# A conditioned encoder layer on one core: the shift and scale of its first norm as columns ahead of the attention, the other rows of the modulation on VectorE during the dilated steps

## Chip, cores and metric

One core of one Trainium2 chip runs the whole layer. The metric is the device time of one execution, in microseconds. The engines are TensorE (PE in the views, PEld its weight loads), VectorE (DVE), ScalarE (ACT), GpSimd (POOL) and SyncE (SP), whose queue here issues the loads and stores. Each has its own instruction stream; they meet at semaphores.

## What is computed

The reference is an encoder layer whose two norms are shifted and scaled by a vector made from a conditioning input c. Cut to what the change touches:

```python
cs = jax.nn.silu(c)
mod = cs @ w_ada[l] + b_ada[l]
sh1, sc1, gt1, sh2, sc2, gt2 = jnp.split(mod, N_MOD, axis=-1)
h = rms_norm(x, g_mix[l]) * (1.0 + sc1[:, None]) + sh1[:, None]
x = x + gt1[:, None] * token_mixer(h, positions, w_in[l], ...)
h = rms_norm(x, g_ffn[l]) * (1.0 + sc2[:, None]) + sh2[:, None]
x = x + gt2[:, None] * hier_moe(h, w_group[l], ...)
return rms_norm(x, g_final)
```

x is 2048 x 1024, c is 1 x 1024, w_ada is 1024 x 6144 (24 MB of float32). The token mixer begins with a projection of h, a dilated attention with strides 1, 4 and 16 (four heads each) and a windowed attention. Only sh1 and sc1 are needed before it; gt1, sh2, sc2 and gt2 are used from the output projection on.

## The kernel before

**Modulation.** The six rows are computed in 12 chunks of 512 columns (mod_chunk, lines 1630 to 1644). The weights of a chunk come in two halves of 1 MB in a ring of four buffers, wada (ada_half, line 453). For each of 8 blocks of 128 rows, TensorE holds one column of silu(c) and moves the 128 x 512 weights (line 1638); a matmul adds the bias row (line 1644). VectorE copies the row out of PSUM, with the gain for rows 1 and 4 (take_row, lines 1175 to 1190), and SP stores rows 4 and later of these copies to DRAM (row_out, line 461). After chunk 4 TensorE turns the first four copies (row 0, the shift, and row 1, the scale) into columns A1 and B1, by matmuls of a 1 x 128 piece with a 1 x 1 one (line 1661).

**First norm.** x comes in four rounds of four tiles of 128 rows. ScalarE sums the squares (squares, line 853) and takes the root, VectorE makes mean and reciprocal (row_stats, lines 1194 and 1197), ScalarE scales each row tile into xn (scale_row, line 860), TensorE turns it in eight transposes into PSUM (turn_first, line 1651), and VectorE writes hT = A1 * turned + B1 in eight instructions (take_tile, line 1204). Two tiles follow each of the chunks 4 to 11. Beside it the 16 pieces of the first pass's weights come in, ScalarE rounds them (w_hi, line 845) and GpSimd subtracts (w_lo, line 731).

**Steps.** The projection takes 8 passes of 16 tiles, 128 steps, in four groups of 32: strides 1, 4, 16, and the windowed attention. Every engine runs the same `schedule` (lines 391 to 418), which calls its own `step(T, ...)`. Step T works on four tiles at once: it projects tile T, rotates and turns tile T-1, scores tile T-2 and finishes tile T-3. A group has 4 steps in line, then a loop of two steps an iteration, then 2 in line. In a step of the dilated groups TensorE issues 12 matmuls of the projection, waits for the rotated queries and keys, turns them (line 1687), 6 more matmuls, the transposes of the probabilities (line 1704), the scores (line 1718), 6 matmuls, and the product with v (line 1737). VectorE rotates (lines 1251 to 1255), copies q and k out (1269 to 1272), adds the mask, takes the maximum and its negative (1290 to 1301) and copies the output row (1314); its next instruction is the rotation of the next step. ScalarE rounds the next tile into h_hi (line 839) and the next weight piece, GpSimd subtracts both (h_lo line 724, w_lo line 731), SP stores the output row (line 515) and loads a weight piece (line 467).

Of the kernel before, what the change touches and what calls it, by code (L numbers as in the profile page):

```python
# [5 lines left out]
F32 = mybir.dt.float32  # L6
# [10 lines left out]
P = 128  # L17
# [25 lines left out]
NORM_FROM = 4  # L43
assert 2 * (N_MOD * D // CHUNK - NORM_FROM) == TT
# [64 lines left out]
def body(nc, A, out, ctx):  # L109
# [26 lines left out]
    ones_row = keep("ones_row", [1, 2])  # L136
# [30 lines left out]
    v_dil = m2("v_dil", [P, TT + 1, P])  # L167
    kT_swa = m2("kT_swa", [P, SEQ + 2 * P])
# [16 lines left out]
    c_sil = m0("c_sil", [P, KD])
    bias_rows = m0("bias_rows", [MOD_CHUNKS, CHUNK])
    gain = m0("gain", [1, D])
    mod_row = [m0(f"mod_row{r}", [1, CHUNK]) for r in range(4)]
# [201 lines left out]

    def schedule(eng, step):
# [12 lines left out]
        for g in range(4):  # L404
            T0 = g * TILES_PER_GROUP
            for T in range(T0, T0 + 4):
                straight(T)
            end = T0 + TILES_PER_GROUP - 2
            if g < 3:
# [34 lines left out]
    def _(sp):  # L444
# [1525 lines left out]
```

## Time and profile before

| | |
|---|---|
| median of 3 runs | 3067.68 us (3066.09 to 3070.32) |
| the profiled execution | 3061.92 us |
| its span, first to last instruction | 3059.7 us |
| mean granted clock of TensorE | 0.954 |
| PE busy, share of the span | 2762.8 us, 90% |
| DVE | 1735.5 us, 57% |
| ACT | 1502.2 us, 49% |
| POOL | 817.3 us, 27% |

Times in the rows further down are microseconds from the start of that span. A row of a timeline gives start, duration, engine, line, operation, output and inputs; x8 is eight such instructions merged, and what stands in brackets is idle time of the engine just before, with what ended it. Matmuls overlap, so a group's duration is a little longer than the distance to the next. The granted clock is a share of 2.4 GHz.

### The profile page before, as it was taken

To read this page: it belongs to the slowest core of one execution; us is meant where nothing else is said; L and a number is where in the kernel's file an instruction comes from. 1 tells how busy PE (TensorE), PEld (TensorE's weight loads), DVE (VectorE), ACT (ScalarE), POOL (GpSimd) and SP (SyncE) were. 2 spreads that over 40 slices of the span, in tenths; PEclk is the share of its full clock that TensorE was granted. 3 is DMA by queue.
4 is the path that set the end of the run, shared out by engine and by line. 5 is a ranking of instruction groups with operands and counts; after the bars stand their busy time and mean duration, and the time that the engine had idled before them with its cause. 6 is when DMAs were issued, how large, how long until landed. Compare 5 with 4: busy or idle time off the path is not lost.

```text
span 3059.7 us, 49933 instructions
## 1 busy us (share of the span) xinstructions
PE 2762.8 (90%) x14228; PEld 2320.1 (76%) x14229; DVE 1735.5 (57%) x3141; ACT 1502.2 (49%) x2615; POOL 817.3 (27%) x617
## 2 busy tenths in 40 slices
PE   8899999999999996899999799759999999999960
PEld 2399999999888875788888588647777787877740
DVE  3555655566667666545441244476765635375859
ACT  2455666667544443444432222246655634375744
POOL 1244444554322112244434111101111111111110
PEclk9999999999999998899999899869999999999985
DMA  7500000000000002443433344358976835486978
GB/s 263 202 24 25 27 23 25 25 24 25 22 19 16 10 11 64 133 138 129 138 121 113 137 165 161 128 196 309 345 273 249 302 144 219 140 329 235 366 285 339
DMA packets 195890, 451.19 MB, mean 147 GB/s; under 512 B 39959, under 2 KB 91159, under 8 KB 193773
## 3 DMA queue, kind: packets, MB, share of 16 engines
q1 hardware_dynamic: 176812, 389.46, 36.1%
q0 software_dynamic: 14400, 52.44, 4.5%
q10 hardware_dynamic: 4608, 8.39, 0.7%
q8 instruction: 41, 0.67, 0.1%
q14 instruction: 29, 0.23, 0.0%
HBM read 380.01 MB, written 70.21 MB: 147 GB/s over the span
## 4 chain that ended last, share of the span: by engine, by line
PE 72%; DVE 9%; issue 8%; DMA 6%; ACT 3%; DVEq 1%; POOL 1%; SPq 1%; ACTq 0%; POOLq 0%
PE bank L1672 14%; PE bank L1887 13%; PE bank L1771 5%; PE bank L1815 4%; DMA sb_w_in<-in_w_gate_up 3%; PE S_ps L1898 3%; PE E_ps L1898 3%; PE O_ps L1737 3%; PE S_ps L1771 3%; PE S_ps L1718 3%; PE E_ps L1771 3%; PE S_ps L1720 3%; PE bank L1638 2%; PE E_ps L1704 2%; PE S_ps L1815 1%
## 5 line engine op out<-in xcount | busy, mean ns | idle before, releaser
L1887 PE MATMUL bank<-sb_gu,sb_x_hiT 128*128 (+1 forms) x1568 | 500.5, 401 | 16.7 <-DVE sb_x_loT L1542 16.7
L724 POOL TENSOR_TENSOR sb_h_lo<-sb_hT,sb_h_hi 128x1024 fp32r<-128x1024 f32 x128 | 336.9, 2632 | 611.1 <-ACT sb_h_hi L839 611.1
L1672 PE MATMUL bank<-sb_w_hi,sb_h_hi 128*128 (+1 forms) x1024 | 402.0, 393 | 15.4 <-issue 9.0
L1887 PEld LDWEIGHTS bank<-sb_gu,sb_x_hiT 128*128 128x128 f32 x1568 | 297.7, 192 | 82.5 <-issue 17.7
L1672 PE MATMUL bank<-sb_w_hi,sb_h_lo 128*128 (+1 forms) x1024 | 344.7, 337 | 0.0
L1672 PE MATMUL bank<-sb_w_lo,sb_h_hi 128*128 (+1 forms) x1024 | 343.9, 336 | 0.0
L1528 DVE TENSOR_TENSOR sb_gu<-sb_w_in,sb_gu 128x1024 f32 (+1 forms) x256 | 303.4, 1223 | 60.0 <-ACT sb_gu L1069 55.7
L1069 ACT ACTIVATE sb_gu<-sb_w_in 128x1024 f32 (+1 forms) x256 | 262.8, 1057 | 129.5 <-DMA sb_w_in<-in_w_gate_up 114.8
L1887 PE MATMUL bank<-sb_gu,sb_x_loT 128*128 (+1 forms) x784 | 312.0, 398 | 0.0
L763 POOL TENSOR_TENSOR sb_g_lo<-sb_g_raw,sb_g_hi 128x1408 fp32r<-128x1408 f32 x64 | 212.5, 3341 | 338.1 <-ACT sb_g_hi L944 338.1
L1672 PEld LDWEIGHTS bank<-sb_w_hi,sb_h_hi 128*128 128x128 f32 x1024 | 193.9, 189 | 31.1 <-issue 19.1
L910 ACT ACTIVATE sb_eT<-E_ps 128x512 f32<-128x512 f32 (+1 forms) x160 | 108.5, 678 | 203.9 <-PE E_ps L1704 203.9
L919 ACT ACTIVATE sb_e_sb<-sb_e_sb,sb_o_row 128x256 f32<-128x256 f32 (+1 forms) x320 | 173.6, 545 | 61.1 <-DVE sb_snk L1306 57.0
L1672 PEld LDWEIGHTS bank<-sb_w_lo,sb_h_hi 128*128 128x128 f32 x1024 | 194.4, 190 | 10.4
L839 ACT ACTIVATE sb_h_hi<-sb_hT 128x1024 fp32r (+1 forms) x128 | 195.8, 1530 | 12.9 <-DVE sb_hT L1204 11.8
L1672 PEld LDWEIGHTS bank<-sb_w_hi,sb_h_lo 128*128 128x128 f32 x1024 | 193.0, 188 | 0.0
L1887 PEld LDWEIGHTS bank<-sb_gu,sb_x_loT 128*128 128x128 f32 x784 | 150.3, 192 | 34.1
L803 POOL COPY sb_gi<-sb_gather_idx 128x1 int32 (+1 forms) x51 | 15.6, 305 | 568.3 <-PE S_ps L1877 524.3
L1290 DVE TENSOR_TENSOR sb_e_sb<-S_ps,sb_mask_dil 128x512 f32<-128x512 f32 x96 | 66.4, 692 | 153.3 <-PE S_ps L1718 153.3
L1537 DVE TENSOR_TENSOR sb_dn_lo<-sb_w_in,sb_dn_hi 128x1024 fp32r<-128x1024 f32 x128 | 148.2, 1221 | 7.9 <-ACT sb_dn_hi L1083 7.9
L887 ACT ACTIVATE sb_qk_raw<-bank 128x256 f32<-128x256 f32 (+1 forms) x128 | 51.0, 398 | 173.2 <-PE bank L1672 173.2
L1295 DVE TENSOR_REDUCE sb_mx<-sb_e_sb 128x2 f32<-128x512 f32 (+1 forms) x160 | 126.6, 791 | 7.7
(346 smaller groups left out, 6106.5 us busy)
## 6 DMA issues: line engine op xcount, KB each, us to landing
sb_w_in<-in_w_gate_up SPq DMA_DIRECT2D x256, 512.0 KB, 5.3
sb_w_in<-in_w_expert_down SPq DMA_DIRECT2D x128, 512.0 KB, 5.5
sb_g_raw<-in_w_gb SPq DMA_DIRECT2D x64, 704.0 KB, 4.1
sb_wada<-in_w_ada SPq DMA_DIRECT2D x24, 1024.0 KB, 7.7
sb_yp<-y_d SPq DMA_DIRECT2D x16, 1024.0 KB, 6.7
sb_w_raw<-in_w_qkv SPq DMA_DIRECT2D x128, 96.0 KB, 2.0
sb_x_round<-in_x SPq DMA_DIRECT2D x4, 2048.0 KB, 12.6
mT_d<-sb_mg ACTq DMA_DIRECT2D x32, 256.0 KB, 2.1
```

Source lines behind the costliest of these rows:

```text
L724: nc.gpsimd.tensor_tensor(h_lo[c][:], tile_src(g, T), h_hi[c][:].bitcast(F32), ALU.subtract).then_inc(sem("h_lo_ready"), 1)
L763: nc.gpsimd.tensor_tensor(g_lo[c][:, cols], g_raw[j][:], g_hi[c][:, cols].bitcast(F32), ALU.subtract).then_inc(sem("g_lo_ready"), 1)
L839: nc.scalar.activation(h_hi[c][:], hT[:, :, ds(tok, P, step=dilation(g))], ACT.Copy).then_inc(sem("h_hi_ready"), 1)
L919: last = nc.scalar.activation(e_sb[u][:, h, 0:w], e_sb[u][:, h, 0:w], ACT.Exp, bias=row[:, h, HD:HD + 1], scale=SCALE, accum_out=row[:, h, ...
L1069: nc.scalar.activation(gu[:, ds(gu_row(e, 0, k), 1), :], w_in[slot][:].rearrange("p (a n) -> p a n", a=1), ACT.Copy).then_inc(sem("gu_hi_r ...
L1528: nc.vector.tensor_tensor(gu[:, ds(gu_row(e, 1, k), 1), :], raw, gu[:, ds(gu_row(e, 0, k), 1), :].bitcast(F32), ALU.subtract).then_inc(sem ...
L1537: nc.vector.tensor_tensor(dn_lo[:, k, :], w_in[(KD + k) % RING][:], dn_hi[:, k, :].bitcast(F32), ALU.subtract).then_inc(sem("dn_lo_ready"), 1)
L1672: last = nc.tensor.matmul(bank[c][:, 0:PASS_COLS].rearrange("p (a m) -> p a m", a=1), x[c][:, k, :], w[:, ds(row + k, 1), :], start=(k == ...
L1771: nc.tensor.matmul(PS[4 * c + j][:].rearrange("p (a n) -> p a n", a=1), w[:, col:col + P], x[:, k:k + 1, :], start=(k == 0 and a == 0), st ...
L1815: last = nc.tensor.matmul(PS[2 * c + j][:], x[c][:, k, :], w[:, k, j * 512:(j + 1) * 512], start=(k == 0 and a == 0), stop=(k == KD - 1 an ...
L1887: last = nc.tensor.matmul(PS[j][:].rearrange("p (a n) -> p a n", a=1), x[:, k, :], gu[:, ds(gu_row(e, part, k), 1), j * DE:(j + 1) * DE], ...
L1898: last = nc.tensor.matmul(PS[4 + j][:], x[:, k, :], w[:, k, j * 512:(j + 1) * 512], start=(k == 0 and a == 0), stop=(k == KE - 1 and a == 2))
```

## The change

The first norm's two rows are computed directly as columns: TensorE holds a 128 x 128 block of the weights and moves one column of silu(c) (4 chunks of 32 such matmuls, into 16 columns of PSUM); bias and gain come as columns by DMA, and three VectorE instructions make B1 and A1. The chunks of the four other rows, 64 pieces of 128 x 512 weights, are loaded one per step during steps 0 to 63; VectorE multiplies each by its column of silu(c) and adds it up over 8 pieces, TensorE sums the 128 partitions by one matmul with a column of ones, VectorE adds the bias (and gain), and SP stores the row. Groups 0 and 1 are written in line, without loops. In the first norm GpSimd scales the odd row tiles and ScalarE takes half of each odd turned tile; the first pass's weights come as two loads, and the differences of the first tile go ahead of the clearing of GpSimd's buffers.

```diff
-NORM_FROM = 4
+FIRST_MOD = 4
...
+LATE_CHUNKS = MOD_CHUNKS - FIRST_MOD
+LATE = LATE_CHUNKS * KD
...
+    def late_piece(T):
+        return T if isinstance(T, int) and 0 <= T < LATE else None
+    def late_due(T, after):
+        if isinstance(T, int) and T - after >= KD - 1 and (T - after) % KD == KD - 1 and (T - after) // KD < LATE_CHUNKS:
+            return (T - after) // KD
+        return None
...
-            for T in range(T0, T0 + 4):
+            end = T0 + TILES_PER_GROUP - 2
+            for T in range(T0, end if g < 2 else T0 + 4):
                 straight(T)
...
+        def late_in(m):
+            wait(sp, sem("late_added"), m - 1)
+            j, k = FIRST_MOD + m // KD, m % KD
+            sp.dma_start(late_w[m % 2][:].rearrange("p (a n) -> p a n", a=1), wv[:, k:k + 1, j * CHUNK:(j + 1) * CHUNK]).then_inc(sem(f"late_in{m % 2}"), 16)
...
+        sp.dma_start(bias_col[:], A["b_ada"][0:1, 0:2 * D].rearrange("a (j p) -> p (a j)", p=P), ...
+        sp.dma_start(gain_col[:], A["g_mix"][0:1, :].rearrange("a (j p) -> p (a j)", p=P), ...
+        x_in_round(0)
...
+        for n in range(MOD_HALVES):
+            ada_half(n)
+        x_in_round(1)
+        for h in range(2):
+            rows = slice(h * (KD // 2), (h + 1) * (KD // 2))
+            sp.dma_start(w_first[:, rows, :].rearrange("p (a k) m -> p a k m", a=1), wq[:, 0:1, rows, :]).then_inc(sem(f"w_in{h}"), 16)
         for n in range(TT, TT + 2):
             piece(n, n % 2)
+        x_in_round(2)
+        x_in_round(3)
+        sp.wait_ge(sem("h_all"), TT)
+        sp.wait_ge(sem("h_all_act"), TT // 2)
+        late_in(0)
         def step(T, c, gs, loads):
             g = gs[4]
+            if late_piece(T) is not None and T + 1 < LATE:
+                late_in(T + 1)
+            if late_piece(T) is not None and T % KD == KD // 2:
+                late_offsets_in(T // KD)
+            if late_due(T, 4) is not None:
+                late_out(late_due(T, 4))
...
+        for t in range(1, TT, 2):
+            pool.wait_ge(sem("rstd"), t // ROUND + 1)
+            wait(pool, sem("xT_done"), t - 1)
+            nc.gpsimd.tensor_scalar(xn[1][:], x_round[t // ROUND % 2][:, t % ROUND, :], rstd1[:, t % ROUND:t % ROUND + 1], None, ALU.mult).then_inc(sem("xn_ready1"), 1)
+            if t >= TT // 2:
+                lower_first((t - TT // 2) // 2)
         pool.wait_ge(sem("h_all"), TT)
-        pool.wait_ge(sem("rows_out"), 16 * (MOD_CHUNKS - NORM_FROM))
+        pool.wait_ge(sem("h_all_act"), TT // 2)
+        lower_tile(0, 0, 0)
...
+        for q in range(ROUNDS):
+            squares(q)
...
+            for r in range(0, ROUND, 2):
+                if q > 0:
+                    take_tile(ROUND * (q - 1) + r + 1)
+                scale_row(ROUND * q + r)
+                if q >= 2:
+                    raise_first(2 * (q - 2) + r // 2)
...
+            link(nc.vector.tensor_tensor(B1[:], bank[2][:, 0:KD], bias_col[:, 0:KD], ALU.add))
+            link(nc.vector.tensor_tensor(A1[:], bank[2][:, KD:2 * KD], bias_col[:, KD:2 * KD], ALU.add))
+            link(nc.vector.scalar_tensor_tensor(A1[:], A1[:], 1.0, gain_col[:], ALU.add, ALU.mult))
...
-            for k in range(KD):
+            for k in range(KD // (t % 2 + 1)):
...
+        row_stats(1)
+        take_columns()
+        for t in range(TT):
             take_tile(t)
-            take_tile(t + 1)
-            if t % ROUND == 2 and t + 2 < TT:
-                row_stats(t // ROUND + 1)
+            if t % ROUND == ROUND - 1 and t // ROUND + 2 < ROUNDS:
+                row_stats(t // ROUND + 2)
...
+        def late_add(m):
+            i, k = m // KD, m % KD
+            dve.wait_ge(sem(f"late_in{m % 2}"), 16 * (m // 2 + 1))
+            wait(dve, sem("late_added"), m)
+            acc, w, by = late_sum[i % 2][:], late_w[m % 2][:], c_sil[:, k:k + 1]
+            if k == 0:
+                wait(dve, sem("late_mm"), i - 1)
+                ins = nc.vector.tensor_scalar(acc, w, by, None, ALU.mult)
+            else:
+                ins = nc.vector.scalar_tensor_tensor(acc, w, by, acc, ALU.mult, ALU.add)
+            ins.then_inc(sem("late_added"), 1)
+        def late_take(i):
...
+            ins = nc.vector.tensor_tensor(late_row[:], PS[4][0:1, :], late_bias[:], ALU.add)
+            if j // 2 == 4:
+                link(ins)
+                ins = nc.vector.scalar_tensor_tensor(late_row[:], late_row[:], 1.0, late_gain[:], ALU.add, ALU.mult)
+            ins.then_inc(sem("late_rows"), 1)
...
             if gs[1] == 3 and g2 != 3:
                 rotary(T, 3)
+            if late_piece(T) is not None:
+                late_add(T)
+            if late_due(T, 3) is not None:
+                late_take(late_due(T, 3))
...
+            for h in range(2):
+                n = 2 * j + h
+                pe.wait_ge(sem(f"slot_in{n % 4}"), 16 * (n // 4 + 1))
+            for c in range(CHUNK // P):
+                col = bank[2][:, 4 * j + c:4 * j + c + 1]
+                for k in range(KD):
+                    w = wada[(2 * j + k // (KD // 2)) % 4][:, k % (KD // 2), c * P:(c + 1) * P]
+                    last = nc.tensor.matmul(col, w, c_sil[:, k:k + 1], start=(k == 0), stop=(k == KD - 1))
+            last.then_inc(sem("mod_mm"), 2)
...
+        for j in range(FIRST_MOD):
             mod_chunk(j)
+            if j == 1:
+                turn_first(0)
+                turn_first(1)
+        for t in range(2, TT):
+            turn_first(t)
...
                 project(T, c, g, (0, 1, 2, 3))
+            if late_due(T, 2) is not None:
+                i = late_due(T, 2)
+                pe.wait_ge(sem("late_added"), KD * (i + 1))
+                wait(pe, sem("late_rows"), i)
+                nc.tensor.matmul(PS[4][0:1, :], ones_col[:], late_sum[i % 2][:], start=True, stop=True).then_inc(sem("late_mm"), 1)
```

## Rows read from the trace of the kernel before

**Rows 1.** The chain that ended last, to the first projection: start, us, what

```profile
123.22 6.96 PE bank L1638 x16
...
132.25 5.21 DVE sb_hT L1204 x16
137.46 4.60 issue
142.06 6.84 PE bank L1672 x24
```

**Rows 2.** Windows: stretch, us, busy (x count) by engine, granted clock, DMA share, GB/s

```profile
9.00:13.00 4.00, 4.00 (x9) 0.76 (x8) 0.00 (x0) 0.00 (x0) 3.27 (x6) 1.00 0.68 28
18.00:30.00 12.00, 9.06 (x20) 1.58 (x21) 6.18 (x6) 3.81 (x7) 0.00 (x0) 0.91 1.04 399
55.47:58.58 3.11, 3.11 (x29) 3.11 (x28) 0.00 (x0) 0.00 (x0) 0.00 (x0) 1.00 0.00 0
59.57:63.19 3.62, 3.62 (x18) 3.28 (x18) 2.35 (x8) 1.15 (x1) 0.00 (x0) 0.50 0.23 29
```

**Rows 3.** Timeline of TensorE, first transpose of a step, six of the dilated steps

```profile
169.26 0.27 PE L1687 MATMUL bank<-sb_ident,sb_qk_rot 128*128 128x128 f32 x1
...
368.34 0.27 PE L1687 MATMUL bank<-sb_ident,sb_qk_rot 128*128 128x128 f32 x1
...
374.92 0.27 PE L1687 MATMUL bank<-sb_ident,sb_qk_rot 128*128 128x128 f32 x1
...
402.56 0.27 PE L1687 MATMUL bank<-sb_ident,sb_qk_rot 128*128 128x128 f32 x1
...
409.54 0.27 PE L1687 MATMUL bank<-sb_ident,sb_qk_rot 128*128 128x128 f32 x1
...
575.74 0.27 PE L1687 MATMUL bank<-sb_ident,sb_qk_rot 128*128 128x128 f32 x1
```

**Rows 4.** Timeline of TensorE's weight loads, the second tile turned

```profile
61.13 1.72 PEld L1651 LDWEIGHTS E_ps<-sb_ident,sb_xn 128*128 128x128 f32 x8
```

**Rows 5.** Timeline of VectorE, one tile of the first norm

```profile
73.39 2.64 DVE L1204 TENSOR_SCALAR sb_hT<-S_ps,sb_A,sb_B 128x128 f32<-128x128 f32 x8 [0.42 <-PE S_ps L1651]
```

**Rows 6.** Timeline of ScalarE, the first norm's second round and the first h_hi

```profile
74.23 1.06 ACT L853 ACTIVATE sb_xn<-sb_x_round 128x1024 f32<-128x1024 f32 x1 [9.23 <-issue]
...
78.94 1.28 ACT L855 ACT_TABLE_LOAD   x1
...
80.69 2.19 ACT L860 ACTIVATE sb_xn<-sb_x_round,sb_rstd 128x1024 f32<-128x1024 f32 x2 [0.24 <-DVE sb_rstd L1197]
...
137.48 1.06 ACT L839 ACTIVATE sb_h_hi<-sb_hT 128x1024 fp32r<-128x1024 f32 x1 [11.78 <-DVE sb_hT L1204]
```

**Rows 7.** Timeline of GpSimd, the first two h_lo, and a weight piece in group 1

```profile
139.61 4.68 POOL L724 TENSOR_TENSOR sb_h_lo<-sb_hT,sb_h_hi 128x1024 fp32r<-128x1024 f32 x2
...
365.76 0.61 POOL L731 TENSOR_TENSOR sb_w_lo<-sb_w_raw,sb_w_hi 128x192 fp32r<-128x192 f32 x1
```

**Rows 8.** Groups by form up to 142 us, VectorE: count | busy us, mean ns | idle before

```profile
L1190 DVE COPY sb_mod_row<-bank 1x512 f32<-1x512 f32 x8 | 5.4, 676 | 39.1 <-PE bank L1644 39.1
...
L1225 DVE SCALAR_TENSOR_TENSOR sb_cos_t<-sb_sin_t 128x1536 f32<-128x1536 f32 x1 | 1.8, 1757 | 0.0
...
L1215 DVE TENSOR_SCALAR sb_cos_t<-sb_sin_t 128x1536 f32<-128x1536 f32 x1 | 1.0, 960 | 0.0
```

**Rows 9.** Timeline of VectorE in a step written in line, group 1

```profile
366.39 0.29 DVE L1314 COPY sb_o_row<-O_ps 128x128 f32<-128x128 f32 x1
366.60 0.41 DVE L1251 TENSOR_TENSOR sb_qk_rot<-sb_qk_raw,sb_cos_t 128x256 f32<-128x256 f32 x1
...
367.46 0.42 DVE L1255 TENSOR_TENSOR sb_qk_rot<-sb_qk_rot,sb_qk_tmp 128x256 f32<-128x256 f32 x1
```

**Rows 10.** DMA issues from 142 to 580 us: count, KB each, us to landing

```profile
sb_w_raw<-in_w_qkv SPq DMA_DIRECT2D x64, 96.0 KB, 2.0
```

**Rows 11.** Line 1687: TensorE idle before it (us, times) until

```profile
  DVE sb_qk_rot L1255: 5.2, 18
```

More of the change, by code:

```diff
@@ L180, in body @@
     rden = m2("rden", [P, 2])
+    late_w = [m2(f"late_w{c}", [P, CHUNK]) for c in range(2)]
+    late_sum = [m2(f"late_sum{c}", [P, CHUNK]) for c in range(2)]
+    late_row = m2("late_row", [1, CHUNK])
     assert m2.at <= top_start, (m2.at, top_start)
+    in_swa = Plan(kT_swa_at + P * 4)
+    late_bias = in_swa("late_bias", [1, CHUNK])
+    late_gain = in_swa("late_gain", [1, CHUNK])
     m0 = Plan(first_pass_end)
+    w_first = m0("w_first", [P, KD, PASS_COLS])
     c_col = m0("c_col", [P, KD])
[L185 to L188, printed above, removed]
+    bias_col = m0("bias_col", [P, 2 * KD])
+    gain_col = m0("gain_col", [P, KD])
     wada = [m0(f"wada{r}", [P, KD // 2, CHUNK]) for r in range(4)]
@@ L1195, in row_stats @@
             dve.wait_ge(sem("rms"), q + 1)
-            wait(dve, sem("xn_ready"), ROUND * q)
+            for r in range(2):
+                wait(dve, sem(f"xn_ready{r}"), ROUND // 2 * q)
             nc.vector.reciprocal(rstd1[:], rms1[:]).then_inc(sem("rstd"), 1)
@@ L1631, in mod_chunk @@
         def mod_chunk(j):
-            wait(pe, sem("mod_row"), j - 1)
-            out_row = bank[j % 2][0:1, :]
-            for k in range(KD):
-                n = 2 * j + k // (KD // 2)
-                if k % (KD // 2) == 0:
-                    pe.wait_ge(sem(f"slot_in{n % 4}"), 16 * (n // 4 + 1))
-                last = nc.tensor.matmul(out_row, c_sil[:, k:k + 1], wada[n % 4][:, k % (KD // 2), :], start=(k == 0), stop=False)
-                if k == KD // 2 - 1:
-                    last.then_inc(sem("mod_mm"), 1)
-            if j == 0:
-                pe.wait_ge(sem("g_in"), 32)
-            nc.tensor.matmul(out_row, ident[0:MOD_CHUNKS, j:j + 1], bias_rows[:], start=False, stop=True).then_inc(sem("mod_mm"), 1)
+            for h in range(2):
[7 more added lines that the diff above has]
+            last.then_inc(sem("mod_mm"), 2)
         def turn_first(t):
-            pe.wait_ge(sem("xn_ready"), t + 1)
+            pe.wait_ge(sem(f"xn_ready{t % 2}"), t // 2 + 1)
             wait(pe, sem("h_all"), t - 1)
+            if t % 2 == 1:
+                wait(pe, sem("h_all_act"), t // 2)
             for k in range(KD):
@@ L1652, in turn_first @@
             last.then_inc(sem("xT_done"), 1)
-        for j in range(MOD_CHUNKS):
+        for j in range(FIRST_MOD):
             mod_chunk(j)
-            if j == NORM_FROM:
-                pe.wait_ge(sem("mod_row"), NORM_FROM)
-                for col in range(2 * KD):
-                    row = 2 * (1 - col // KD) + col % KD // 4
-                    last = nc.tensor.matmul(bank[2][:, col:col + 1], mod_row[row][0:1, (col % 4) * P:(col % 4 + 1) * P], ones_row[0:1, 0:1], start=True, stop=True)
-                last.then_inc(sem("cols_mm"), 1)
-            if j >= NORM_FROM:
-                turn_first(2 * (j - NORM_FROM))
-                turn_first(2 * (j - NORM_FROM) + 1)
+            if j == 1:
[3 more added lines that the diff above has]
+            turn_first(t)
         pe.wait_ge(sem("h_all"), TT)
+        pe.wait_ge(sem("h_all_act"), TT // 2)
         def project(T, c, g, ks):
```

149 lines of the change are left out of this document (69 added, 80 removed).

## The prediction

> **What bounds it.** I read the chain of waits up to the first projection first, then the instructions behind it engine by engine, then the dilated steps. The chain says that until the first projection at 142.06 us TensorE sets the pace: each modulation chunk is 6.96 us of matmuls plus a bias matmul, two tiles are turned after it, and VectorE's last two tiles, 5.21 us, and 4.60 us of hand-over follow [rows 1]. Loads are not the limit there, since the queues move 399 GB/s when asked [rows 2]. In the steps TensorE is again the pace: 60 of them, from the first transpose of projection 3 to that of projection 63, take 575.74 - 169.26 = 406.5 us, 6.77 each, but a step written in line takes 6.59 (368.34 to 374.92), and the looped steps of the group with stride 4 take 6.98 (402.56 to 409.54) [rows 3]. So two prices decide: how fast the new way reaches the first projection, and whether a VectorE instruction more per step shows.
>
> **Before the projection.** Removed are eight of the twelve chunks, 56 us of the chain and their bias matmuls, and the 16 one-column matmuls (32 instructions) that make columns. What remains are four chunks, but each now has the weights as the stationary operand: 4 columns x 8 rows = 32 matmuls, two instructions each, 64 loads of 128 columns with one column moving. The kernel before has that kind: line 1661. It ran 28 loads in 3.11 us, 0.111 each, while the granted clock was 1.00 (2.4 GHz), and in the midst of them, after 58.58 us, the clock fell to 0.50 (1.2 GHz); the 16 transposes behind it ran wholly at 0.50 [rows 2], 8 loads in 1.72 us, 0.215 each [rows 4]. A chunk is thus 7.1 us at the upper level and 13.8 at the lower. I take the lower: until the projection the change issues nothing but this kind and transposes, starts from an idle engine, and both kinds stood at 0.50 here. Both ends are kept for the range.
>
> The Trainium skill (TensorE: Matmul & The Clock Gate, LDWEIGHTS) prices a load by its columns alone, P/1.2 ns, 107 ns for 128, at either level; a chunk would be 6.8 us. The loads of rows 4 at 0.50 took 215 ns, so the trace differs and the measurement decides.
>
> Step by step. (1) The first two weight halves. Ahead of them in SP's queue now stand the columns of bias and gain (3,072 elements of 4 B), the first 2 MB of x and the positions. The 4,096 4-byte elements of the positions were most of a 4 us stretch at 28 GB/s [rows 2]; so under 3 us for the new ones (1.5 taken), 5.2 for x and 5.2 for 2 MB of weights at 399 GB/s, some 5.5 for the positions, from a start near 3: 20.5 us. (2) Four chunks, 55.0 us, and tiles 0 and 1 turned between them, 3.4: 78.9. Halves 4 to 7 wait on the chunk two before, but land under the chunk between, and the first pass's weights, now two loads of 768 KB instead of sixteen pieces, follow them with the second x under chunks 2 and 3. (3) Three short VectorE instructions and their signals, 1.3: columns at 80.2 (before, they stood at about 60). (4) Sixteen tiles: VectorE takes all of the even ones, 2.57 us, and half of the odd, 1.28 [rows 5]; ScalarE has the other half. Eight pairs are 31.2 us. At 0.50 an even tile's eight transposes (1.72 and 0.45 of signals) outlast the odd half by 0.8, some six times: 5. (5) New waits on VectorE: the row statistics of rounds 2 and 3 now stand behind tiles 3 and 7, and VectorE's tiles queue behind them. ScalarE can square round 2 only after it scaled row 6, and that waits for tile 4 to be turned, which waits for tile 2 to be taken. From there: transposes 1.72 and signal 0.35, scaling 1.05, four squares 4.7 (74.23 to 78.94), the table 1.28 [rows 6], root, reciprocal and signals 0.7: 9.8, less tile 3's 1.35 that runs beside it, 8.4 us of stop. Round 3 needs no table but has a weight piece and half a tile ahead: 8.2. (6) GpSimd scales the odd rows now. The trace has no such instruction of its; ScalarE's 1.05 for the same row and GpSimd's own 2.34 for two operands (4.68 is two) [rows 6, 7] bound it, and I take the second as the nearer. It and the 128x768 differences (three quarters of 2.34) fit beside VectorE's stops: nothing, and without that cover odd tiles would follow GpSimd at 4.1 us a pair, 0.2 over VectorE's 3.9. (7) h_hi 1.06 [rows 6] and now h_lo at once, 2.34, signals 0.3: 3.7; the clearing of buffers goes behind it, where the first projection's 6.84 us [rows 1] hide it.
>
> Sum: 80.2 + 31.2 + 5 + 8.4 + 8.2 + 3.7 = 136.7 against 142.06: 5.4 us gained, where the removal of two thirds of the weight traffic seems to promise far more.
>
> **In the steps.** Gained: groups 0 and 1 are written in line. The straight steps stand at 6.59 in the trace, even with stride 4, against 6.77 on average. Added each step at VectorE's end: one 128x512 instruction, with the rotation of the next projection behind it, and TensorE's transposes behind that. Its price: a third of the 1,757 ns of the 128x1536 one is 586, the 1x512 row has 676 [rows 8]; instructions overlap by 0.08 (o_row's copy at 366.39 took 0.29, the next stood at 0.21 behind it), so 0.62. The slack: the rotation ends at 367.46 + 0.42 = 367.88, the transposes start at 368.34 [rows 3, 9]: 0.46, of which I count 0.05 for the signal (an estimate). So 0.62 - 0.41 = 0.21 us per step, 6.80; bounds 0.12 and 0.35. The eight first pieces are a plain multiply (128x1536 took 960 ns, a third 320) and fit the slack. 53 x 6.80 + 7 x 6.59 = 406.5: what the straight code gives, the pieces take back.
>
> Then eight times: a matmul of 512 moving columns on TensorE, 0.87 (an eighth of the chunk's 6.96), of which 0.21 falls into the wait for the rotation: 5.3 us. And late_take, 0.62 more ahead of the rotation, plus 0.9 for each of the two rows with a gain: 6.8. Together 12.1.
>
> DMAs of the steps: 64 pieces of 256 KB, 8 rows out, 8 offsets and two gains in, all on SP. A 96 KB piece lands in 2.0 us [rows 10], and a late piece is asked for a step ahead (6.6 us): nothing. SP's new waits ask for what VectorE did a step before, while the store of o_row behind them waits for this step's copy anyway. The store's and weight piece's issue slip by under 1 us, with steps to spare.
>
> Sum: -5.4 + 0 + 12.1 = +6.7 us. The profiled execution took 3061.92; its sum is 3068.6. The median of the runs lies 5.8 above that execution, so the forecast on the median is 3074.4.
>
> **Rivals.** (a) The clock stands at 1.00 under the column matmuls: chunks of 7.1 us. Columns would stand near 56, the tile phase would keep its 52 us with round 1's statistics close behind, first projection near 111, or 105 if the transposes rise too: -31 or -37 and +12, so 3049 or 3043. Faster; it decides as soon as a chunk stays under 10.6 us (four times 3.2 is the way from +6.7 to -6.1). For it: the chunks of before ran at 1.00. Against: what the engine did when it fell to 0.50 was line 1661, the kind that the new chunks are made of. (b) Only the tiles' transposes rise to 1.00: 7.4 less, 3067. Against it the 16 at 0.50. (c) The late work hides elsewhere and steps stand at 6.59: 11 us off and half of the 12.1, about 3057. Against: where TensorE sat idle before the transposes, it was the rotation that it waited for [rows 11]. (d) Steps in line stall on their own code, or late pieces come late, 0.2 us a step: 64 x 0.2 = 13, 3087. Against: the straight steps of rows 3. (e) VectorE's piece and GpSimd's subtractions hold each other up, 0.6 a step and more. The last of them ends at 366.37, VectorE's piece would start at 366.60 [rows 7, 9]: close, so I count it within (d). (f) A load costs the same at both levels: 64 x 0.111, the time of (a). Against: rows 4.
>
> The Trainium skill (SBUF — State Buffer, SBUF: two separate sides) says that a VectorE instruction with two SBUF inputs and a GpSimd one that reads SBUF shut each other out for a whole instruction; that is (e)'s mechanism, and no row here has the two at once. Rule (f) is the one quoted from the skill above.
>
> **Numbers.** Forecast 0.64, its own range 3065 to 3084 (slack 0.12 to 0.35 a step is -5 to +7; first landing 2 us either way). (a) 0.13, (b) 0.09, (c) 0.04, (d) with (e) 0.08, (f) 0.02. What a measurement of this kernel can tell is about 0.2%, 6.1 us; the forecast's +6.7 lies on that edge. Slower: half of the forecast, (d), a little of (b): 0.41. Same: 0.37. Faster: (a), (f), (c), the tails of (b) and the forecast: 0.22. The range 3046 to 3088 reaches to the upper time of (a) and to (d); it leaves out the lower time of (a) and what lies past (d).
>
> **What would show it.** Right: TensorE's granted clock 0.50 through its column matmuls, 64 in 13.7 us; two stops of 8 us on VectorE after tiles 3 and 7; first projection at 134 to 139 us; steps at 6.8 with TensorE waiting on the rotation, and steps 9, 17, ... some 0.7 longer. Wrong: chunks at 7 us; VectorE's piece in idle time with steps at 6.6; gaps on TensorE marked as issue in the line-written steps.

## The result, and the profile after

The changed kernel takes 3089.37 us (median of 4 runs, 3087.64 to 3090.75) against 3066.89 for the kernel before in the same comparison: ratio 1.0073, 95% interval 1.0057 to 1.0089. That is 22.5 us slower; the forecast was 3074.4, its range ended at 3088. The profiled execution has a span of 3086.5 us against 3059.7, 26.8 more; the stretches below are taken from these two executions.

Ahead of the attention the forecast held. The chain of waits of the changed kernel (start, us, what), which answers to [rows 1]:

```profile
75.00 5.99 PE bank L1723 x28
81.72 2.65 DVE sb_hT L1265 x8
...
92.36 1.14 ACT sb_sq L904 x2
...
98.76 2.54 DVE sb_hT L1265 x8
...
133.52 1.06 ACT sb_h_hi L890
134.74 2.35 POOL sb_h_lo L766
137.33 6.12 PE bank L1750 x24
```

TensorE's timeline has the first two chunks as one row, 13.7 us a chunk:

```profile
22.92 27.44 PE L1723 MATMUL bank<-sb_c_sil,sb_wada 128*128 128x1 f32 x128 [22.92 <-DMA sb_wada<-in_w_ada]
```

TensorE's column matmuls end at 81.0, VectorE's tiles begin at 81.72, the chain passes through ScalarE's squares where VectorE's statistics queue behind tile 3, and the first projection begins at 137.33 instead of 142.06: 4.7 us gained, 5.4 forecast.

The loss is in the steps. From the first transpose of projection 2 to that of projection 64 the kernel before took 582.33 - 162.21 = 420.1 us; the changed one takes 607.59 - 156.84 = 450.8, 30.6 more. The two rows of the kernel before:

```profile
162.21 0.33 PE L1687 MATMUL bank<-sb_ident,sb_qk_rot 128*128 128x128 f32 x1 [0.29 <-DVE sb_qk_rot L1255]
...
582.33 0.27 PE L1687 MATMUL bank<-sb_ident,sb_qk_rot 128*128 128x128 f32 x1
```

The timeline of the changed kernel, chosen rows of VectorE, GpSimd and TensorE put together in order of time; L1321 is the multiply-add of a late piece, L1330 the row with bias (late_take), L1309 the last addition of the rotation, L766 GpSimd's subtraction, L1765 the summing matmul, L1770 the first transpose of a step. It answers to [rows 3, 9]:

```profile
156.84 0.33 PE L1770 MATMUL bank<-sb_ident,sb_qk_rot 128*128 128x128 f32 x1 [0.43 <-DVE sb_qk_rot L1309]
...
198.28 1.02 PE L1765 MATMUL S_ps<-sb_late_sum,sb_ones_col 128*1 128x512 f32 x2
199.23 0.33 PE L1770 MATMUL bank<-sb_ident,sb_qk_rot 128*128 128x128 f32 x1
...
203.96 0.29 DVE L1393 COPY sb_o_row<-O_ps 128x128 f32<-128x128 f32 x1 [0.27 <-PE O_ps L1820]
204.17 0.74 DVE L1321 SCALAR_TENSOR_TENSOR sb_late_sum<-sb_late_w,sb_c_sil,sb_late_sum 128x512 f32<-128x512 f32 x1
204.83 0.42 DVE L1305 TENSOR_TENSOR sb_qk_rot<-sb_qk_raw,sb_cos_t 128x256 f32<-128x256 f32 x1
...
205.69 0.42 DVE L1309 TENSOR_TENSOR sb_qk_rot<-sb_qk_rot,sb_qk_tmp 128x256 f32<-128x256 f32 x1
206.09 2.38 POOL L766 TENSOR_TENSOR sb_h_lo<-sb_hT,sb_h_hi 128x1024 fp32r<-128x1024 f32 x1 [4.80 <-ACT sb_h_hi L890]
206.17 0.33 PE L1770 MATMUL bank<-sb_ident,sb_qk_rot 128*128 128x128 f32 x1
...
211.09 0.74 DVE L1321 SCALAR_TENSOR_TENSOR sb_late_sum<-sb_late_w,sb_c_sil,sb_late_sum 128x512 f32<-128x512 f32 x1
211.75 0.67 DVE L1330 TENSOR_TENSOR sb_late_row<-S_ps,sb_late_bias 1x512 f32<-1x512 f32 x1
...
213.00 2.36 POOL L766 TENSOR_TENSOR sb_h_lo<-sb_hT,sb_h_hi 128x1024 fp32r<-128x1024 f32 x1 [3.98 <-ACT sb_h_hi L890]
213.19 2.45 DVE L1309 TENSOR_TENSOR sb_qk_rot<-sb_qk_rot,sb_qk_tmp 128x256 f32<-128x256 f32 x1
215.69 0.33 PE L1770 MATMUL bank<-sb_ident,sb_qk_rot 128*128 128x128 f32 x1 [2.71 <-DVE sb_qk_rot L1309]
...
224.22 0.33 PE L1770 MATMUL bank<-sb_ident,sb_qk_rot 128*128 128x128 f32 x1
...
607.59 0.33 PE L1770 MATMUL bank<-sb_ident,sb_qk_rot 128*128 128x128 f32 x1
```

Four things are to be read here, each from one transpose to the next (steps not shown are from the same view).

- A common step is 6.92 (199.23 to 206.17 is 6.94). The late piece holds VectorE for 0.66 (204.17 to 204.83) ahead of the rotation, and the step is 0.33 longer than the 6.59 of a step in line.
- The eight steps with a summing matmul take 7.70: TensorE gives it 0.95 (198.28 to 199.23) and gets none of it back.
- Three of the steps with a late_take, all in group 0, take 9.53 (206.17 to 215.69). The row pushes the rotation back by 0.6, so its last addition is issued at 213.19, 0.19 after GpSimd's subtraction has begun. It takes 2.45 instead of 0.42 in all three of these steps, and ends 0.28 behind the subtraction (215.64, 215.36); in the step before, the addition began 0.40 ahead of the subtraction. The steps with a take in group 1 are 7.50, with a gain 8.22: there ScalarE's h_hi is longer (2.04 against 1.05) and the subtraction begins later, behind the addition.
- Behind two of those three stops the next step takes 8.5 (215.69 to 224.22).

Why the next step is long is in the windows (stretch, us, busy (x count) of PE, PEld, DVE, ACT, POOL, granted clock, DMA share, GB/s), for the stretch behind the stop and the one after it:

```profile
215.70:219.50 3.80, 3.80 (x15) 3.52 (x16) 0.87 (x3) 0.60 (x1) 0.39 (x1) 0.55 0.00 0
219.50:223.00 3.50, 3.50 (x24) 3.45 (x23) 2.53 (x6) 1.80 (x7) 0.00 (x0) 1.00 0.02 5
```

After TensorE stood idle for 2.71 us the granted clock was 0.50 for most of the first stretch (0.55 on the mean, 15 matmuls) and 1.00 in the second (24 matmuls in less time). The step is 1.6 us longer than a common one. Behind the third stop the clock stayed at 1.00, and the next step there is 6.92.

### The profile page after: what moved, and what is told of

Same layout as the page of the kernel before. It is cut to its first block, busy times and chain, and to the rows that moved or that the text cites. A ratio compares the mean times of both kernels' runs of the same rounds, so it can differ in the third digit from the quotient of the medians.

```text
span 3086.5 us, 47280 instructions
## 1 busy us (share of the span) xinstructions
PE 2743.8 (89%) x14252; PEld 2360.7 (76%) x14253; DVE 1765.7 (57%) x3172; ACT 1498.3 (49%) x2627; POOL 842.2 (27%) x613
## 4 chain that ended last, share of the span: by engine, by line
PE 68%; DVE 13%; issue 8%; DMA 5%; ACT 3%; DVEq 1%; SPq 1%; POOL 1%; ACTq 0%; POOLq 0%
PE bank L1970 13%; PE bank L1750 11%; PE bank L1854 5%; PE bank L1898 4%; PE O_ps L1820 4%; PE S_ps L1981 3%; PE E_ps L1981 3%; DMA sb_w_in<-in_w_gate_up 3%; PE S_ps L1801 3%; PE S_ps L1854 3%; PE E_ps L1854 3%; PE S_ps L1803 2%; PE E_ps L1787 2%; PE bank L1723 2%; PE S_ps L1898 1%
## 5 line engine op out<-in xcount | busy, mean ns | idle before, releaser
L766 POOL TENSOR_TENSOR sb_h_lo<-sb_hT,sb_h_hi 128x1024 fp32r<-128x1024 f32 x128 | 337.3, 2635 | 640.8 <-ACT sb_h_hi L890 640.8
L1750 PE MATMUL bank<-sb_w_hi,sb_h_hi 128*128 128x384 f32 (+1 forms) x1024 | 402.9, 393 | 6.1 <-POOL sb_h_lo L766 5.5
L1750 PE MATMUL bank<-sb_w_hi,sb_h_lo 128*128 128x384 f32 (+1 forms) x1024 | 345.3, 337 | 0.0
L1750 PE MATMUL bank<-sb_w_lo,sb_h_hi 128*128 128x384 f32 (+1 forms) x1024 | 344.5, 336 | 0.0
L1750 PEld LDWEIGHTS bank<-sb_w_lo,sb_h_hi 128*128 128x128 f32 x1024 | 194.6, 190 | 10.5
L890 ACT ACTIVATE sb_h_hi<-sb_hT 128x1024 fp32r<-128x1024 f32 (+1 forms) x128 | 195.6, 1528 | 4.8 <-POOL sb_v_swa L799 4.6
```

The costliest lines, as they stand in the source:

```text
L766: nc.gpsimd.tensor_tensor(h_lo[c][:], tile_src(g, T), h_hi[c][:].bitcast(F32), ALU.subtract).then_inc(sem("h_lo_ready"), 1)
L890: nc.scalar.activation(h_hi[c][:], hT[:, :, ds(tok, P, step=dilation(g))], ACT.Copy).then_inc(sem("h_hi_ready"), 1)
L1750: last = nc.tensor.matmul(bank[c][:, 0:PASS_COLS].rearrange("p (a m) -> p a m", a=1), x[c][:, k, :], w[:, ds(row + k, 1), :], start=(k == ...
```

## The experiments

Theory 1 was that the late instructions cost by where they stand, on the loop from the copy of the output row over the rotation to the transposes, and by the exclusion of VectorE and GpSimd (rival (e) of the prediction: of two instructions that exclude each other, the one that comes second waits until the first has ended). The rivals were that steps in line cost by their own code, that the late loads stall something, and, ahead of the projection, other readings of TensorE's clock. "62 steps" is the stretch from projection 2 to projection 64, from the timeline of each run's profiled execution; each ratio is to runs of the kernel before made beside it, whose medians lie between 3063.81 and 3066.89.

| run | 62 steps, us | median, us | ratio, 95% interval |
|---|---|---|---|
| before | 420.1 | 3066.89 | 1 |
| after | 450.8 | 3089.37 | 1.0073 (1.0057 to 1.0089) |
| no late arithmetic | 409.7 | 3154.21 | not comparable, see below |
| take moved | 436.5 | 3072.74 | 1.0025 (1.0015 to 1.0034) |
| both moved | 436.5 | 3068.50 | 1.0017 (1.0001 to 1.0032) |
| adds on GpSimd | 456.3 | 3093.73 | 1.0095 (1.0075 to 1.0115) |
| rows ahead | 450.8 | 3070.19 | 1.0017 (1.0004 to 1.0030) |
| warm start | 450.8 | 3091.40 | 1.0071 (1.0044 to 1.0097) |
| before, in line | 409.6 | 3051.17 | 0.9951 (0.9937 to 0.9966) |
| sum in PSUM | 419.1 | 3056.70 | 0.9975 (0.9958 to 0.9991) |
| rows ahead, sum in PSUM | 419.1 | 3036.46 | 0.9904 (0.9887 to 0.9922) |
| the same, copies first | 419.0 | 3035.60 | 0.9906 (0.9891 to 0.9921) |

**No late arithmetic.** It leaves out the whole computation of the late rows, and what is stored for them is ones. The expert stage then works on other values and routes other rows (1760 instead of 1568 matmuls of the expert weights with x_hiT), and the stretch behind the steps is 104 us longer. So the total, 3154.21 where 3047 to 3051 was expected, says nothing of the late rows; only the steps are read.

```diff
 def late_add(m):
-    (multiply, or multiply and add)
+    dve.sem_inc(sem("late_added"), 1)
 def late_take(i):
-    (bias, gain)
+    dve.sem_inc(sem("late_rows"), 1)
-            if late_due(T, 2) is not None:
-                (summing matmul)
```

> The changed kernel with its late loads and stores and all its line-written steps, but with the arithmetic of the late rows left out (no multiply-add on VectorE, no summing matmul, no row with bias; the stored rows are ones). Theory 1 (the late instructions cost by where they stand, between the copy of the output row and the rotation): the 62 steps between the transposes of projections 2 and 64 take 6.6 each, 410 us instead of 451, total 3047 to 3051. Theory 2 (steps written in line are slow by their own code) and theory 3 (the late loads hold something up): the steps stay above 6.8, total 3070 or more.

First transposes of projections 2 and 64 in the timeline of this run:

```profile
156.29 0.33 PE L1755 MATMUL bank<-sb_ident,sb_qk_rot 128*128 128x128 f32 x1 [0.28 <-DVE sb_qk_rot L1310]
...
566.00 0.27 PE L1755 MATMUL bank<-sb_ident,sb_qk_rot 128*128 128x128 f32 x1
```

Nearly all steps are 6.59, 566.00 - 156.29 = 409.7 in all. The 64 late loads and the code in line are both still there, and the next run has 409.6 without the loads, so neither costs anything; the 41 us up to 450.8 are the arithmetic, where it stands.

**The kernel before with groups 0 and 1 in line.**

```diff
-            for T in range(T0, T0 + 4):
+            end = T0 + TILES_PER_GROUP - 2
+            for T in range(T0, end if g < 2 else T0 + 4):
                 straight(T)
...
```

> The kernel before, with groups 0 and 1 written in line as in the changed kernel and nothing else. Theory 1: the 62 steps between the transposes of projections 2 and 64 take 409 to 411 us instead of 420, total 10 us less, 3055 to 3058. Theory 2 (steps in line cost by their own code): 420 or more, total 3066 or more.

The same two transposes in the timeline of this run:

```profile
160.65 0.33 PE L1689 MATMUL bank<-sb_ident,sb_qk_rot 128*128 128x128 f32 x1 [0.29 <-DVE sb_qk_rot L1257]
...
570.23 0.27 PE L1689 MATMUL bank<-sb_ident,sb_qk_rot 128*128 128x128 f32 x1
```

409.6 us, as forecast, and the kernel is 0.49% faster than before. Its median, 3051.17, lies 4 us under the 3055 to 3058 expected; the steps are as expected, so that lies outside them, and its cause is open. So the change as a whole hides a gain: its loops written out are worth 10.5 us in the steps by themselves. The prediction's "what the straight code gives" was right.

**Take moved.** The row with bias goes from the end of VectorE's step to behind the copy of k.

```diff
                 last.then_inc(sem("qk_ready"), 1)
+            if late_due(T, 2) is not None:
+                late_take(late_due(T, 2))
...
-            if late_due(T, 3) is not None:
-                late_take(late_due(T, 3))
```

> Only the eight rows with bias (late_take) moved, from ahead of the rotation to behind the copy of k, where VectorE waits 1.47 us for the scores. Theory 1, with the exclusion of VectorE and GpSimd: the three steps of 9.53 and the two of 8.5 behind them become 6.92, since the last addition of the rotation no longer falls into GpSimd's subtraction, and the others of 7.50 and 8.22 become 6.92 too: 11.6 + 3.2 = 15 us less, total 3074 to 3075. Rival (the row is late because its matmul is late, so the wait goes along with it): the eight steps stay 0.6 to 2.6 too long, total 3085 or more.

The same step on VectorE's timeline as at 211.09 above:

```profile
211.17 0.74 DVE L1321 SCALAR_TENSOR_TENSOR sb_late_sum<-sb_late_w,sb_c_sil,sb_late_sum 128x512 f32<-128x512 f32 x1
...
212.68 0.42 DVE L1309 TENSOR_TENSOR sb_qk_rot<-sb_qk_rot,sb_qk_tmp 128x256 f32<-128x256 f32 x1
```

The addition is back at 0.42, no step is above 7.72, and 14.3 of the 450.8 us are gone: the rows cost that much where they stood, 6.8 in the prediction.

**Both moved.** The multiply-add goes to the same place.

```diff
                 last.then_inc(sem("qk_ready"), 1)
+            if late_piece(T) is not None:
+                late_add(T)
...
```

> The multiply-add of every step moved to the same place too, behind the copy of k. With the exclusion: in group 0, where GpSimd's subtraction ends 0.9 us after the copy of k, the piece ends as the scores come and steps are 6.6; in group 1, where the subtraction ends 2.2 us after it, the piece takes 2.9 us, the mask comes 1.3 us late and steps are about 7.3; total about 3075. Without an exclusion: the piece fits the 1.47 us of waiting in both groups, steps are 6.6 throughout, total about 3056.

Timeline, one step of group 0, one step with a first piece (L1319, the plain multiply), and two steps of group 1; L773 is GpSimd's weight piece:

```profile
180.01 2.38 POOL L766 TENSOR_TENSOR sb_h_lo<-sb_hT,sb_h_hi 128x1024 fp32r<-128x1024 f32 x1 [3.23 <-ACT sb_h_hi L890]
...
181.05 1.89 DVE L1321 SCALAR_TENSOR_TENSOR sb_late_sum<-sb_late_w,sb_c_sil,sb_late_sum 128x512 f32<-128x512 f32 x1
182.35 1.05 POOL L773 TENSOR_TENSOR sb_w_lo<-sb_w_raw,sb_w_hi 128x192 fp32r<-128x192 f32 x1
...
187.64 1.64 DVE L1319 TENSOR_SCALAR sb_late_sum<-sb_late_w,sb_c_sil 128x512 f32<-128x512 f32 x1
...
400.43 2.90 POOL L766 TENSOR_TENSOR sb_h_lo<-sb_hT,sb_h_hi 128x1024 fp32r<-128x1024 f32 x1 [2.63 <-ACT sb_h_hi L890]
...
400.72 3.16 DVE L1321 SCALAR_TENSOR_TENSOR sb_late_sum<-sb_late_w,sb_c_sil,sb_late_sum 128x512 f32<-128x512 f32 x1
...
408.13 0.48 DVE L1319 TENSOR_SCALAR sb_late_sum<-sb_late_w,sb_c_sil 128x512 f32<-128x512 f32 x1
```

As the exclusion has it: the piece takes 1.89 and 3.16 instead of 0.74, and ends 0.55 behind the end of GpSimd's subtraction both times (182.94 and 182.39, 403.88 and 403.33). GpSimd's next instruction then waits for it in turn (1.05 instead of 0.59). In group 0 this still fits the wait for the scores and steps are 6.59; in group 1 they are 7.0 to 7.35 (those with the matmul 7.6 in group 0, 7.8 to 7.9 in group 1). The steps sum to what "take moved" has. The expected total of 3075 is missed by 6.5 us. The profiled execution reached its first transpose 3.5 us earlier than that of "take moved" (142.4 against 145.9), by the clock ahead of the projection (see "Warm start"); whether that holds for the other executions is open.

**Adds on GpSimd.** A multiply and an addition behind GpSimd's weight piece, the rows with bias as in "take moved".

```diff
...
+                nc.gpsimd.tensor_scalar(w, w, by, None, ALU.mult).then_inc(sem("late_mul"), 1)
+                pool.wait_ge(sem("late_mul"), m - i)
+                ins = nc.gpsimd.tensor_tensor(acc, acc, w, ALU.add)
...
```

> The multiply-adds on GpSimd, as a multiply and an addition, behind its weight piece, where it idles 4.0 us a step in group 0 and 3.5 in group 1; the rows with bias as in the run before. Theory 1: VectorE's loop is free of them, steps are 6.6 and the eight with a summing matmul 7.5; total about 3056, if the two GpSimd instructions, 1.4 and 1.2 us by halves of the scaling (2.84) and the subtraction (2.34), end before the rotation. Rival (the exclusion works the other way round: the rotation waits for GpSimd): steps 6.9 and more, total 3075 or more.

GpSimd's addition (L813) and subtraction on the timeline, and the two instructions of the rotation that meet them:

```profile
208.92 1.41 POOL L813 TENSOR_TENSOR sb_late_sum<-sb_late_sum,sb_late_w 128x512 f32<-128x512 f32 x1
209.09 1.39 DVE L1323 SCALAR_TENSOR_TENSOR sb_qk_tmp<-sb_qk_raw,sb_sin_t 128x128 f32<-128x128 f32 x1
...
210.68 2.34 POOL L766 TENSOR_TENSOR sb_h_lo<-sb_hT,sb_h_hi 128x1024 fp32r<-128x1024 f32 x1 [0.35 <-ACT sb_h_hi L907]
210.72 2.59 DVE L1326 TENSOR_TENSOR sb_qk_rot<-sb_qk_rot,sb_qk_tmp 128x256 f32<-128x256 f32 x1
```

Theory 1's number was wrong, the rival's right: 456.3 us. The piece is off VectorE, but GpSimd's addition holds the rotation for a whole instruction (0.28 becomes 1.39), and where that makes the last addition late it meets the subtraction too. Steps without the matmul are mostly 6.7 to 7.2 in group 0, three of them 9.5, and 7.3 in group 1. Moving the work to the engine that it collided with moved the collision along.

**Sum in PSUM.** As "both moved", but the running sum lies in PSUM, so the piece has one input in SBUF; the last of eight writes to SBUF, and the matmul's row goes to another bank.

```diff
-                ins = nc.vector.tensor_scalar(acc, w, by, None, ALU.mult)
+                ins = nc.vector.tensor_scalar(PS[4][:], w, by, None, ALU.mult)
...
-                ins = nc.vector.scalar_tensor_tensor(acc, w, by, acc, ALU.mult, ALU.add)
+                ins = nc.vector.scalar_tensor_tensor(acc if k == KD - 1 else PS[4][:], w, by, PS[4][:], ALU.mult, ALU.add)
...
```

> As the run with both pieces behind the copy of k, but the running sum of a chunk lies in PSUM, so that a late piece has one input in SBUF instead of two (the last of the eight writes its sum to SBUF for the matmul, whose row goes to another bank). If the exclusion is one of VectorE instructions with two SBUF inputs: the piece takes 0.75 while GpSimd subtracts, steps are 6.6 in both groups and 7.6 where the matmul is, 417 us from the transposes of projection 2 to those of 64 (451 in the changed kernel), total 3053 to 3058. Rival (GpSimd holds up whatever VectorE writes or reads here): group 1 stays at 7.0 to 7.3, total 3066 to 3070.

Timeline, a last and a first piece in group 0, and a piece of group 1:

```profile
182.94 2.38 POOL L766 TENSOR_TENSOR sb_h_lo<-sb_hT,sb_h_hi 128x1024 fp32r<-128x1024 f32 x1 [3.66 <-ACT sb_h_hi L890]
...
183.98 0.74 DVE L1321 SCALAR_TENSOR_TENSOR sb_late_sum<-sb_late_w,sb_c_sil,S_ps 128x512 f32<-128x512 f32 x1
...
189.53 2.38 POOL L766 TENSOR_TENSOR sb_h_lo<-sb_hT,sb_h_hi 128x1024 fp32r<-128x1024 f32 x1 [3.66 <-ACT sb_h_hi L890]
...
190.57 0.75 DVE L1319 TENSOR_SCALAR S_ps<-sb_late_w,sb_c_sil 128x512 f32<-128x512 f32 x1
...
373.24 2.90 POOL L766 TENSOR_TENSOR sb_h_lo<-sb_hT,sb_h_hi 128x1024 fp32r<-128x1024 f32 x1 [3.17 <-ACT sb_h_hi L890]
373.27 0.75 DVE L1321 SCALAR_TENSOR_TENSOR S_ps<-sb_late_w,sb_c_sil,S_ps 128x512 f32<-128x512 f32 x1
```

The piece and the subtraction now run side by side at their own prices: 48 of the 64 pieces begin inside a subtraction, and none takes more than 0.76. The last piece of a chunk (183.98) has one input in PSUM but writes to SBUF, so for this instruction it is the second input that counts and not the output. Steps are 6.59 in both groups and 7.63 with the matmul; 419.1 us, 417 expected. With the prologue of the change as it is, this is 0.25% faster than the kernel before.

**Warm start.** Sixteen matmuls of 384 moving columns ahead of the first chunk.

```diff
...
+        for _ in range(16):
+            nc.tensor.matmul(PS[7][:, 0:PASS_COLS], ident[:], w_hi[:, KD, :].bitcast(F32), start=True, stop=True)
         for j in range(FIRST_MOD):
```

> Sixteen matmuls of 384 moving columns put ahead of the first chunk, while the weights are still on their way. Theory 1 (the loads with one moving column cost 0.21 us at 0.50 and 0.10 at 1.00, and the engine falls back to 0.50 while it does only these): the first of them run at 0.10, then 0.21 again; the four chunks take 46 to 53 us instead of 55; total 3080 to 3088. Rival (they stay at 1.00 once there): four chunks in 28 us, total 3060 to 3066. Rival (a load costs 0.21 at both levels): nothing changes, total 3089.

Windows of this run, columns as above:

```profile
10.00:17.00 7.00, 6.03 (x19) 3.24 (x17) 0.37 (x2) 4.79 (x9) 5.65 (x11) 1.00 0.65 78
...
64.00:78.00 14.00, 14.00 (x67) 14.00 (x67) 0.35 (x2) 8.94 (x12) 0.00 (x0) 0.50 0.59 234
```

As a way to gain time it failed: the matmuls ended 6.7 us before the weights were there, the clock was back at 0.50 when the chunks began, and nothing was gained. The rival with one price at both levels has the time right and the reason wrong, as the two windows further down show. The run answers the question of the clock all the same: it stood at 0.50 through the column matmuls, which took 54.7 us as they did in the changed kernel. There the windows show 1.00 until 93 us, because the trace holds no record of the clock before 93.2; the figure is a gap, not a level. The other level was caught by chance in "both moved", whose records begin at 53 us:

```profile
53.00:56.00 3.00, 3.00 (x29) 3.00 (x28) 0.00 (x0) 0.63 (x1) 2.13 (x1) 1.00 1.05 407
...
58.00:60.00 2.00, 2.00 (x11) 2.00 (x11) 0.00 (x0) 0.00 (x0) 0.00 (x0) 0.50 1.03 411
```

Just after the transposes of tiles 0 and 1 the same matmuls ran at 0.103 us each (29 in 3.00) with 1.00 granted, then at about 0.2 (0.213 from start to start) with 0.50. Whether that happens differs between executions of the same prologue and moves the first transpose by some 4 us (141.6 to 145.9).

**Rows ahead.** The first four chunks in the way of the kernel before.

```diff
-                    last = nc.tensor.matmul(col, w, c_sil[:, k:k + 1], start=(k == 0), stop=(k == KD - 1))
+                last = nc.tensor.matmul(PS[(0, 1, 7)[j % 3]][0:1, :], c_sil[:, k:k + 1], wada[n % 4][:, k % (KD // 2), :], ...)
...
+                last = nc.tensor.matmul(bank[2][:, 4 * j + c:4 * j + c + 1], mod_row[j][0:1, c * P:(c + 1) * P], ones_col[0:1, 0:1], ...)
```

> Only the first four chunks changed back to the way of the kernel before: a column of silu(c) held, 512 columns of weights moving, the four rows copied out by VectorE and turned into columns by matmuls with one row. Theory 1 for the prologue (64 loads a chunk pair with one moving column run at 1.2 GHz, 13.7 us a chunk): a chunk takes 7 us, the columns stand at 58 to 64 us instead of 81, the first projection begins at 116 to 122 instead of 137, total 3067 to 3075. Rival (the statistics and the tiles set the first projection whatever the columns do): it begins after 130, total 3083 or more.

TensorE's timeline, chunk 2 and the turning of row 1:

```profile
38.83 7.03 PE L1731 MATMUL O_ps<-sb_wada,sb_c_sil 128*1 128x512 f32 x16
52.48 1.86 PE L1739 MATMUL bank<-sb_ones_col,sb_mod_row 1*128 1x1 f32 x8 [6.62 <-DVE sb_mod_row L1248]
```

Chunk 2 takes 7.03 instead of 13.7; the other three, with waits and the clock at 0.50 for a part of chunk 3, take 7.9 to 9.0. The columns stand at 65.7, 2 us later than expected, since VectorE's copy of row 1 queued behind the statistics of round 1 and TensorE stood idle for 6.62; the first projection begins at 120.0, 17 us earlier, and the ratio to the kernel before falls from 1.0073 to 1.0017, which is 17 us of gain. The rival is out.

**Both together**, and the same with the copies of rows 1 and 2 ahead of the statistics:

> The two changes that gave the most together: rows for the first four chunks, and the late pieces behind the copy of k with their sum in PSUM. If the two gains are independent (about 18 us ahead of the first projection, 32 in the steps): first projection at 117 to 122 us, steps 6.6 and 7.6 as in the run with the sum in PSUM, total 3034 to 3042, faster than the kernel before and than the kernel before with steps in line. If the earlier start meets loads or statistics that the later one hid: 3045 or more.

> The run with both changes, with VectorE's copies of the second and third row put ahead of the statistics of round 1, since TensorE sat idle for 6.80 us before it could turn the second row. If that idle time sets the columns: columns some 6 us earlier, first projection at 114 to 118 us, total 3028 to 3033. If the statistics of round 1, for which VectorE waits anyway, set the start of the tiles: under 2 us gained, 3034 to 3037.

The gains add up: 3036.46 us, 1.0% faster than the kernel before and faster than the kernel before in line; the first projection begins at 122.3. With the copies moved the chain of waits has the tiles begin at 57.47 and the projection at 111.60:

```profile
57.47 2.65 DVE sb_hT L1272 x8
...
111.60 5.80 PE bank L1769 x24
```

The projection is earlier than even the first expectation had it, and the profiled span is 8 us shorter (3031.4 against 3039.5). But the profiled execution without the copies moved is the slowest of its four (3032.57 to 3041.44), the medians are 3035.60 and 3036.46, and the ratio is 0.9906 (0.9891 to 0.9921): the two can't be told apart by these runs. VectorE's two stops on the statistics of rounds 2 and 3 remain in that chain.

## Why the prediction was wrong

**The clock and the prologue: right.** "A chunk is thus 7.1 us at the upper level and 13.8 at the lower. I take the lower": 13.7, the price at 0.50. The columns stood at 81.7 (80.2 forecast), the two stops of VectorE were 8.3 and 8.0 (8.4 and 8.2), the first projection began at 137.3 (136.7). Part of the closeness is luck: the first chunk began 2.4 later than forecast (22.9), and the three short instructions (0.7 instead of 1.3) and the tiles without the stops (35.5 instead of 36.2) gave some of it back. The 31.2 for eight pairs of 2.57 and 1.28 should have been 30.8. GpSimd's scaling was mis-sized, 2.84 against the 2.34 taken, and hidden as said. Rivals (a), (b) and (f) are out: the level was 0.50, eight of the tiles' transposes took 1.91 to 1.97, and a load's price does depend on the level. The Trainium skill (TensorE: Matmul & The Clock Gate, LDWEIGHTS) gives one price, 107 ns for 128 columns, and names no level of the clock; the runs here agree at 1.00 (103 ns) and not at 0.50 (213 ns).

**The gain of steps in line: right**, 6.59 a step, alone worth 10.5 us in the 62 steps. Rivals (c) and (d) are out: the late work didn't hide, and neither the code in line nor the late loads cost anything.

**Late pieces: right place, wrong size.** "0.62 - 0.41 = 0.21 us per step, 6.80" measured 0.33 and 6.92. The 0.62 doesn't follow from the rows it was read from: 0.586 and 0.676 less the overlap of 0.08 are 0.51 and 0.60; the piece held VectorE for 0.66. In the 54 steps of the 62 that have no summing matmul this is 17.8 us instead of 11.3; the bounds (0.12 to 0.35) held it. The slack itself was right: the transposes come 2.21 us after the copy of the output row (203.96 to 206.17) instead of 1.95 [rows 3, 9], 0.26 later, which is 0.66 less a slack of 0.40. The other 0.07 of the 0.33 lies behind the transposes' start: the first of them takes 0.33 instead of 0.27.

**The summing matmul: 1.11 instead of 0.66** a step (7.70 less 6.59), 8.9 us instead of 5.3. "Of which 0.21 falls into the wait for the rotation" was wrong: the matmul's steps are those with the short first piece, whose rotation had ended (by 198.13) before the matmul began at 198.28. There was no wait to fall into. The matmul itself takes 0.95 (0.87 forecast); the last 0.16 isn't explained by these rows.

**late_take: the step that failed most.** "0.62 more ahead of the rotation, plus 0.9 for each of the two rows with a gain: 6.8" gives what the takes without a collision cost (0.58; 1.30 with a gain), and nothing for a collision. But three of the seven in the 62 steps push the rotation's last addition behind the start of GpSimd's subtraction: 3 x 2.61 + 2 x 1.30 + 2 x 0.58 = 11.6, and 3.2 for the lower clock behind two of the stops: 14.8. The prediction had the mechanism as rival (e), and looked for it at the late piece itself; of the 56 multiply-adds all but one (1.45 at 147.10, beside the subtraction from 145.46) take 0.74 or 0.75. What it did not ask is what else with two SBUF inputs the piece and the row push into GpSimd's time. The trace of before already showed the two engines wait for each other, in the very step of [rows 7, 9]:

```profile
365.96 0.43 DVE L1301 TENSOR_SCALAR sb_o_row<-sb_mx 128x2 f32<-128x2 f32 x1
```

VectorE's negative of the maximum takes 0.17 in all 34 steps from 165 to 580 us in which GpSimd idles at its start; here it takes 0.43 and ends as GpSimd's weight piece ends (366.39 and 366.37). The Trainium skill (SBUF — State Buffer, SBUF: two separate sides) says that an instruction with two SBUF inputs and a GpSimd one that reads SBUF take turns, whole instructions at a time; the traces agree (2.45, 1.89, 3.16), and so does the cure, 0.74 with one of the inputs in PSUM.

**The sum.** Pieces 6.5, matmul 3.6 and takes 8.0 above the forecast are 18.1; the prologue was 0.7 worse. With the forecast of +6.7 that is 25.5 of the 26.8 by which the profiled spans differ. Of the other 1.3 some 0.5 lie in these steps and the rest outside them; the stretch behind projection 64 alone took 2476 to 2488 us in the runs with the same later code, so no cause can be named. On the medians the loss is 22.5 and not 26.8: the median lies 5.0 above the profiled execution before the change and 0.9 above it after.

## What to carry to other kernels

An instruction added to a loop has two prices: its own length less the slack behind it, and what it pushes into another engine's time; so list each instruction with two SBUF inputs that stands close ahead of a GpSimd start, and price the shift for it. Work added beside GpSimd was cheapest here with one of its inputs in PSUM and in a wait off the loop: the same 64 pieces went from 0.33 us a step to nothing. And a change made of several edits is priced edit by edit: the loops written out were a gain of 0.5%, and the rest of this change took back more than twice as much.

## Not expected of the hardware

- A multiply with one SBUF input that runs in 0.48 us (128x512) was held up by GpSimd's subtraction as well (1.64); written to PSUM it took 0.75 and was not held (190.57). The Trainium skill (SBUF — State Buffer, SBUF: two separate sides) names VectorE's 2-port modes beside two inputs as what excludes GpSimd, and the two prices agree with that.
- The instruction that had waited went ahead of the holder's next one: behind a subtraction for which VectorE had waited, GpSimd's weight piece took 1.05 instead of 0.59.
- A stop of TensorE of 2.7 us was followed by a granted clock of 0.50 and 1.6 us more in the next step, twice out of three; a stop thus cost up to 60% more than its own 2.7 us.
- The window view gives 1.00 for a stretch without a clock record. Durations of the same instruction elsewhere (0.213 against 0.103) tell the level.
